# The final norm of a two-layer decoder taken by token rows in the banks of the expert sum

## The edit

In the last layer TensorE multiplies x by the identity into banks 0 to 3 after these are zeroed and before the expert sum starts there, so the banks end up with x plus the expert output, by token rows. For each half of the tokens ScalarE squares a row of 1,024 out of two banks and sums it with `accum_out`, and takes the root of a 128x1 column. VectorE inverts that column and multiplies the banks by it and by the gain, which now lies in SBUF as a row repeated on all partitions and is loaded by a broadcast DMA ahead of the last four weight loads. Each of four stores writes half of the rows of 128 tokens. The copies, the transposes, the add to x, the matmuls with ones and the scaling of before fall away in that layer.

```diff
--- before.py
+++ after.py
@@ -158,7 +158,6 @@
         lower_all = sb("lower_all", [P, DEPTH, HEADS])
         low = sb("low", [P, HEADS])
         oml = sb("oml", [P, HEADS])
-        gfin = sb("gfin", [P, KC])
         eps_pair = sb("eps", [P, 2])
         eps, spare = eps_pair[:, 0:1], eps_pair[:, 1:2]
         rinv = sb("rinv", [P, T])
@@ -257,6 +256,7 @@
         y_rows = part(0, NT, D)
         product = part(24576, T)
         low_half = part(24832, 2, T)
+        gfin = part(25344, D)
 
         lbp = part(P, DEPTH, HEADS)
 
@@ -296,6 +296,9 @@
         def tile_out(n):
             return bank[:, 4 + n % 2, 0:T]
 
+        def row_sum(t):
+            return bank[:, 2 * t:2 * t + 2, :].rearrange("p b n -> p (b n)")
+
         def wide_out(n):
             return bank[:, 4 + n % 2, :].rearrange("p (u t) -> p u t", u=2)
 
@@ -336,8 +339,7 @@
             for k in range(0, KC, 2):
                 sp.dma_start(x[:, k:k + 2, :], a["x"][:, k:k + 2, :]).then_inc(sem(f"x{k}_loaded"), 16)
             load(0, 1)
-            for dst, src in ((freq[:, :], a["c_freq"]), (ident[:, :], a["c_ident"]), (iota_f[:, :], a["c_iota"]),
-                             (gfin[:, :], a["gfin"])):
+            for dst, src in ((freq[:, :], a["c_freq"]), (ident[:, :], a["c_ident"]), (iota_f[:, :], a["c_iota"])):
                 sp.dma_start(dst, src).then_inc(sem("consts"), 16)
             load(0, 2)
             load(0, 3)
@@ -387,15 +389,20 @@
                 gate_tile(NK // GB - 1, 1)
                 refills(GROUPS - 3, (2, 3))
                 refills(GROUPS - 2)
+                if l + 1 == DEPTH:
+                    sp.dma_start(gfin, a["gfin"].partition_broadcast(P).rearrange("p a d -> p (a d)")
+                                 ).then_inc(sem("gfin_loaded"), 16)
                 refills(GROUPS - 1)
                 if l + 1 < DEPTH:
                     refills(GROUPS)
-            for k in range(0, KC, 2):
-                sp.wait_ge(sem("final"), k + 2)
-                sp.dma_start(a["out"][:, k:k + 2, :], h[:, k:k + 2, :]).then_inc(sem("stored"), 16)
-            sp.wait_ge(sem("stored"), KC // 2 * 16)
-
-        N_CONST = 4 * 16
+            for n in range(2 * NT):
+                sp.wait_ge(sem("final"), n + 1)
+                cols = slice(n % 2 * 512, n % 2 * 512 + 512)
+                sp.dma_start(a["out"][bass.ds(n // 2, 1), :, cols].rearrange("a p d -> (a p) d"), y_rows[:, n // 2, cols]
+                             ).then_inc(sem("stored"), 16)
+            sp.wait_ge(sem("stored"), 2 * NT * 16)
+
+        N_CONST = 3 * 16
 
 
         @block.gpsimd
@@ -825,6 +832,11 @@
                 ev("spread_free", BATCHES + 2, BATCHES)
                 for b in range(4):
                     pe.matmul(bank[:, b, :], zeros[:, :], bc(zeros[:, :], 1, 4), start=True, stop=True)
+                if l + 1 == DEPTH:
+                    for t in range(NT):
+                        for k in range(KC):
+                            pe.matmul(bank[:, 2 * t + k // 4, k % 4 * P:(k % 4 + 1) * P], x[:, k, t * P:(t + 1) * P],
+                                      ident[:, :], start=False, stop=True, skip_group_check=True)
 
                 def down(g, s, n, parity):
                     wait_tile(g, s)
@@ -847,17 +859,16 @@
                     for s in range(SLOTS):
                         down(G_TAIL + i, s, NK - AHEAD + i * SLOTS + s, s % 2)
 
-                pe.wait_ge(sem("up_free"), l * NK + NK + 2)
-                for t in range(NT):
-                    for k in range(KC):
-                        if k % 4 == 0:
-                            ev(f"y_out{t}{k // 4}")
-                        m = pe.transpose(bank[:, 4 + k // 2, (k % 2) * T + t * P:(k % 2) * T + (t + 1) * P],
-                                         y_rows[:, t, k * P:(k + 1) * P], ident[:, :])
-                        if t and k % 2:
-                            m.then_inc(sem("y_turned"), 1)
-
-            rms_pairs(DEPTH * SQUARES, 0)
+                if l + 1 < DEPTH:
+                    pe.wait_ge(sem("up_free"), l * NK + NK + 2)
+                    for t in range(NT):
+                        for k in range(KC):
+                            if k % 4 == 0:
+                                ev(f"y_out{t}{k // 4}")
+                            m = pe.transpose(bank[:, 4 + k // 2, (k % 2) * T + t * P:(k % 2) * T + (t + 1) * P],
+                                             y_rows[:, t, k * P:(k + 1) * P], ident[:, :])
+                            if t and k % 2:
+                                m.then_inc(sem("y_turned"), 1)
 
 
         @block.scalar
@@ -1298,8 +1309,20 @@
                     act.activation(y_rows[:, t, half * 512:(half + 1) * 512], bank[:, 2 * t + half, :], ACT.Copy
                                    ).then_inc(sem(f"y_out{t}{half}"), 1)
 
-                if l + 1 < DEPTH:
-                    split_next(GROUPS - 1, 2)
+                if l + 1 == DEPTH:
+                    for t in range(NT):
+                        if t == 0:
+                            ev("down_half", NK, NK)
+                        else:
+                            for s in range(SLOTS):
+                                used(act, l * GROUPS + GROUPS - 1, s)
+                        act.activation(square[:, 4 * t:4 * t + 4, :].rearrange("p k t -> p (k t)"), row_sum(t), ACT.Square,
+                                       accum_out=rsum[:, t:t + 1]).then_inc(sem("row_squared"), 1)
+                        act.wait_ge(sem("row_squared"), t + 1)
+                        act.activation(mx[:, t:t + 1], rsum[:, t:t + 1], ACT.Sqrt, bias=eps[:, :], scale=1.0 / D
+                                       ).then_inc(sem("row_rooted"), 1)
+                    continue
+                split_next(GROUPS - 1, 2)
                 ev("down_half", NK, NK)
                 y_out(0, 0)
                 y_out(0, 1)
@@ -1314,7 +1337,6 @@
                         squares(b - 1)
                 squares(KC // 2 - 1)
 
-            take_root(DEPTH * 3, 0)
 
 
         @block.vector
@@ -1389,16 +1411,6 @@
                 dve.wait_ge(sem("rooted"), n + 1)
                 dve.reciprocal(rinv[:, :], rinv[:, :]).then_inc(sem("inverted"), 1)
                 dve.wait_ge(sem("inverted"), n + 1)
-
-            def scaled(n, gain, done, then=None):
-                invert(n)
-                for k in range(KC):
-                    dve.scalar_tensor_tensor(h[:, k, :], x[:, k, :], gain[:, k:k + 1], rinv[:, :],
-                                             ALU.mult, ALU.mult).then_inc(sem(done), 1)
-                    if k and then:
-                        then(k - 1)
-                if then:
-                    then(KC - 1)
 
             chained = [0]
 
@@ -1949,10 +1961,19 @@
                     tail(i, False)
                 tail(N_TAIL // 4 - 1, True)
 
-                if l + 1 < DEPTH:
-                    link(dve.tensor_copy(small[:, :], smalls[:, l + 1, :]))
-                    for s in range(SLOTS - 1):
-                        low_whole(l * GROUPS + GROUPS, s)
+                if l + 1 == DEPTH:
+                    dve.wait_ge(sem("gfin_loaded"), 16)
+                    for t in range(NT):
+                        dve.wait_ge(sem("row_rooted"), t + 1)
+                        link(dve.reciprocal(mx[:, t:t + 1], mx[:, t:t + 1]))
+                        for half in range(2):
+                            cols = slice(half * 512, half * 512 + 512)
+                            dve.scalar_tensor_tensor(y_rows[:, t, cols], bank[:, 2 * t + half, :], mx[:, t:t + 1], gfin[:, cols],
+                                                     ALU.mult, ALU.mult).then_inc(sem("final"), 1)
+                    continue
+                link(dve.tensor_copy(small[:, :], smalls[:, l + 1, :]))
+                for s in range(SLOTS - 1):
+                    low_whole(l * GROUPS + GROUPS, s)
                 for s in range(SLOTS):
                     used(dve, l * GROUPS + GROUPS - 1, s)
                 dve.tensor_copy(y_rows[:, 1, 0:512], bank[:, 2, :]).then_inc(sem("y_out10"), 1)
@@ -1973,7 +1994,6 @@
                 if l + 1 < DEPTH:
                     fold_pairs(l + 1, link)
 
-            scaled(DEPTH * 3, gfin, "final")
 
 
 def kernel(x, mem, positions, ln_mix, w_in, lb_param, hgrn_norm, swa_sinks, w_br_hgrn, w_br_ret, w_br_swa, w_out,
@@ -2037,7 +2057,7 @@
         "pos": np.asarray(positions),
         "small": np.ascontiguousarray(small.transpose(1, 0, 2)),
         "lb": np.ascontiguousarray(by_chunk(lb_param).transpose(1, 0, 2)),
-        "gfin": by_chunk(ln_final),
+        "gfin": np.asarray(ln_final).reshape(1, D),
         "stream": stream,
         "keys": keys,
         **lay_constants(),
@@ -2046,8 +2066,8 @@
     aps = {n: nc.dram_tensor(f"in_{n}", v.shape, mybir.dt.from_np(v.dtype), kind="ExternalInput").ap()
            for n, v in arrays.items()}
     aps["gates"] = nc.dram_tensor("gates_dram", (CHUNKS, P, NK, CHUNK), F32, kind="Internal").ap()
```

(4 more changed lines are left out.)

## What the kernel has to compute

```python
SEQ, D_MODEL, DEPTH = 256, 1024, 2

def rmsnorm(x, g):
    xf = x.astype(jnp.float32)
    y = xf * lax.rsqrt(jnp.mean(xf * xf, axis=-1, keepdims=True) + EPS)
    if g is not None:
        y = y * g.astype(jnp.float32)
    return y.astype(x.dtype)
...
    for l in range(DEPTH):
        h = rmsnorm(x, ln_mix[l])
        ...                        # three token mixers, gates, projection
        x = x + mixed @ w_out[l]
        x = x + memory_cross_attention(rmsnorm(x, ln_xq[l]), rmsnorm(mem, ln_xkv[l]), w_xq[l], w_xk[l], w_xv[l], w_xo[l])
        x = x + peer_ffn(rmsnorm(x, ln_ffn[l]), peer_wq[l], peer_keys[l], peer_u[l], peer_v[l])

    return rmsnorm(x, ln_final)
```

## The kernel as it stood

| what | value |
|---|---|
| time, median of 3 | 2484.44 us (2483.84 to 2484.47) |
| profiled execution | 2484.94 us, span 2483.1 us |
| PE busy | 2429.6 us (98%) |
| DVE, ACT, POOL busy | 1644.3, 1322.1, 1100.0 us |
| chain that ended last | PE 89%, DVE 6%, ACT 3% |
| a ring load of 512 KB, issue to landing | 3.3 us |
| PE matmuls of the expert sum, L835 | 2048 of w_hi and 1024 of w_lo, 128x512 |

### Its profile

How to read it: one execution, slowest core, us unless ns; L and a number is a source line. 1 busy time by engine, 2 the same in 40 slices (tenths; PEclk the granted TensorE clock), 3 DMA queues, 4 the chain that set the end, 5 groups by cost and what they waited for, 6 DMA issues and landing times.

```text
span 2483.1 us, 44363 instructions
## 1 busy us (share of the span) xinstructions
PE 2429.6 (98%) x16080; PEld 2224.3 (90%) x16080; DVE 1644.3 (66%) x3213; ACT 1322.1 (53%) x2062; POOL 1100.0 (44%) x452
## 2 busy tenths in 40 slices
PE   9999999999999999999999999999999999999998
PEld 8999988999999888888798998889999998888886
DVE  7455733787995666777774566347789955567775
ACT  5575545455555555555545655555645555554554
POOL 5865766786675000000067667767867630000000
PEclk9999999999999999999999999999999999999999
DMA  6533554455767666777654335444556676677773
GB/s 230 174 131 118 169 178 137 156 183 186 247 231 253 219 203 224 242 244 244 203 181 161 128 128 170 168 151 155 183 197 242 238 253 205 214 233 235 236 244 131
DMA packets 186555, 485.58 MB, mean 196 GB/s; under 512 B 14400, under 2 KB 80960, under 8 KB 181824
## 3 DMA queue, kind: packets, MB, share of 16 engines
q1 hardware_dynamic: 179808, 442.74, 53.9%
q10 hardware_dynamic: 6624, 41.16, 4.8%
HBM read 449.24 MB, written 34.60 MB: 195 GB/s over the span
## 4 chain that ended last, share of the span: by engine, by line
PE 89%; DVE 6%; ACT 3%; issue 1%; POOL 0%; DMA 0%; SPq 0%; DVEq 0%; ACTq 0%
PE banks L835 28%; PE banks L476 13%; PE banks L478 13%; PE banks L477 13%; PE banks L781 5%; PE banks L505 5%; PE banks L811 3%; PE banks L782 2%; PE banks L506 2%; PE banks L645 1%; DVE arena L1658 1%; ACT w_hi L867 1%; PE banks L744 1%; PE banks L728 1%; PE banks L709 1%
## 5 line engine op out<-in xcount | busy, mean ns | idle before, releaser
L406 POOL TENSOR_TENSOR w_lo<-ring,w_hi 128x1024 fp32r<-128x1024 f32 x448 | 1099.8, 2465 | 918.8 <-ACT w_hi L867 918.2
L867 ACT ACTIVATE w_hi<-ring 128x1024 fp32r<-128x1024 f32 x776 | 817.1, 1056 | 413.2 <-PE banks L835 340.2
L476 PE MATMUL banks<-h_r,w_hi 128*128 128x256 f32 x2448 | 698.3, 285 | 0.9 <-ACT arena L942 0.5
L478 PE MATMUL banks<-h_r,w_lo 128*128 128x256 f32 x2448 | 694.0, 283 | 0.0
L477 PE MATMUL banks<-h_r,w_hi 128*128 128x256 f32 x2448 | 693.9, 283 | 0.0
L835 PE MATMUL banks<-w_hi,o_r 128*128 128x512 f32 x2048 | 559.9, 390 | 0.0
L476 PEld LDWEIGHTS banks<-h_r,w_hi 128*128 128x128 f32 x2448 | 471.0, 192 | 2.7 <-issue 1.8
L477 PEld LDWEIGHTS banks<-h_r,w_hi 128*128 128x128 f32 x2448 | 471.0, 192 | 0.5 <-issue 0.5
L478 PEld LDWEIGHTS banks<-h_r,w_lo 128*128 128x128 f32 x2448 | 470.8, 192 | 0.0
L835 PEld LDWEIGHTS banks<-w_hi,o_r 128*128 128x128 f32 x2048 | 380.0, 188 | 79.2
L1865 DVE TENSOR_TENSOR w_lo<-ring,w_hi 128x1024 fp32r<-128x1024 f32 x320 | 389.6, 1218 | 31.4 <-ACT w_hi L867 31.4
(11 more groups left out here) (293 smaller groups left out, 3482.8 us busy)
## 6 DMA issues: line engine op xcount, KB each, us to landing
ring<-in_stream SPq DMA_DIRECT2D x776, 512.0 KB, 3.3
gates_dram<-o_f ACTq DMA_DIRECT2D x32, 1024.0 KB, 5.5
o_f<-gates_dram SPq DMA_DIRECT2D x32, 1024.0 KB, 7.0
arena<-in_mem ACTq DMA_DIRECT2D x2, 1024.0 KB, 13.0
arena<-in_keys ACTq DMA_DIRECT2D x2, 1024.0 KB, 6.9
arena<-in_c_decay ACTq DMA_DIRECT2D x2, 768.0 KB, 5.8
x<-in_x SPq DMA_DIRECT2D x4, 256.0 KB, 5.7
out_dram<-arena SPq DMA_DIRECT2D x4, 256.0 KB, 2.3
```

Source lines behind the costliest of these rows:

```text
L406: pool.tensor_tensor(w_lo[:, s, :], ring[:, s, :], w_hi[:, s, :], ALU.subtract).then_inc(sem(f"low{s}"), 1)
L476: pe.matmul(out, lhs[0], rhs[0], start=first, stop=False)
L478: return pe.matmul(out, lhs[1], rhs[0], start=False, stop=last)
L867: act.activation(w_hi[:, s, :], ring[:, s, :], ACT.Copy).then_inc(sem(f"high{s}"), 1)
```

## On the chip

The edit hardly moved the run time (-0.32%).

The kernel after takes 2476.13 us (median of 8 runs, 2475.27 to 2477.98), the kernel before beside it 2483.88 us (2483.2 to 2485.89). The ratio is 0.9968, with a 95% interval of 0.9957 to 0.9979: 7.75 us faster, 0.3%. The profiled execution of after took 2476.34 us, with a span of 2474.6.

What follows compares the result with a forecast made beforehand. TensorE was taken to bound the kernel up to the end of the expert sum, with a serial tail of 15.5 us behind. Sum: 2484.4 - 9.4 (tail) + 3.5 (x matmuls) - 0.1 (start) = 2478.4 us, range 2476.8 to 2480.4.

Steps and rivals of the forecast that it cites:

- The tail: Serial work behind the last sum matmul, 15.5 us before; the new norm by token rows was to give back about 9.4 us.
- The chain of the first half: Norm of the first 128 tokens, which can begin at 2466.30 us and was to hide behind the second half's chain.
- The x matmuls: Sixteen f32 matmuls of 128 columns ahead of the last layer's sum, priced at 3.4 to 3.6 us, hidden by nothing.
- the ring's slack: Spare time in the ring of loads, where the 512 KB gain broadcast was to land and cost nothing.
- The rival: Broadcast delays the last four weight loads 12 us beyond slack, stalling TensorE in the sum: 2490 us; slower by over 0.2%: 0.03.
- the leaner start: Dropping the tiny gain load at the kernel's start may give 0.2 us; the sum counted 0.1.
- its starting point: Time of the kernel before, taken as 2484.4 us, from which the forecast terms were added and subtracted.

## Afterwards

### Why the prediction was off by 2.3 us

The kernel took 2476.13 us against 2483.88, where 2478.4 was forecast. The main cause of the 7.75 us is the norm by token rows. It cut the serial tail behind the expert sum, from the end of TensorE's last sum matmul to the end of the span, from 15.5 to 5.9 us.

- **The tail.** The forecast gave it 9.4 us back, by the square, root, reciprocal and two products of the second half of the tokens behind the last matmul. The traces show 9.6. The parts lay near the forecast: the square 1.02 us, its row sum 0.19, the root 0.30 instead of 0.20, the products 1.41 together instead of 1.24. From the last matmul of the sum to the last product it is 3.4 us, as forecast, with small misses to either side that cancel. The store behind them took 2.5 us instead of 2.75, and that is the 0.2 us. The chain of the first half did hide behind the second.
- **Which part did it.** With x brought into the banks but the old norm kept, the tail stayed at 15.5 us and the kernel took 2488.77 us against 2485.62 for the old kernel beside it. With the norm by rows but x left out of the sum, and so out of the output, the tail was 5.8 us. x in the banks is a precondition of the norm by rows and gives nothing itself.
- **The x matmuls.** The forecast priced sixteen f32 matmuls of 128 columns at 3.4 to 3.6 us, from eight of them elsewhere in the trace, and said that nothing hides them. They cost 3.57 us: the stretch from the zeroing of the banks to the end of the sum takes 444.64 us with them and 441.07 without them in otherwise the same kernel.
- **The broadcast of the gain.** The forecast had it land in the ring's slack. With it the stretch from the zeroing of the banks to the end of the sum is 444.64 us, and 444.65 in the kernel that has the x matmuls but no broadcast, so it cost nothing. The rival, that it would stall the last weight loads, fell. The broadcast landed 4.2 us after its issue, where ring loads take 3.3.
- **The step that failed.** The forecast added up -9.4, +3.5 and -0.1 for the leaner start, and put the rest of the way to the sum at nothing, without a reason beyond that its instructions were unchanged. But dropping the small tile of the old gain moved all later tiles by 32 bytes in each partition, the 107 KB arena (the large working tile) among them, and with the arena there TensorE runs through the same matmuls faster: 1176 instead of 1172 in the same 140 us of the first layer, and 201.52 us instead of 202.15 for the same 1,688 matmul records ahead of either layer's sum. That is 1.26 us, and each of eight kernels shows the one figure or the other by the place of its arena alone. With only the arena moved, the old kernel took 2482.08 us against 2484.58 (ratio 0.9991, interval 0.9982 to 1.0000). With the arena put back, the new kernel had a ratio of 0.9979 instead of 0.9968, 4.85 us under the old one instead of 7.75. These effects of 2.5 and 2.9 us are larger than 1.26, but the first is uncertain by 2 us to each side and the second by more; whether the place gives anything beyond the 1.26 us stays open.
- **The sum of the misses.** The forecast was 2.3 us too high. 0.5 of it is its starting point: it set out from 2484.4 us, and the old kernel beside the new one took 2483.88. The change itself was forecast at 6.0 us and came to 7.75. The tail's 9.6, the matmuls' 3.6 and the arena's 1.3 make 7.3; the last 0.5 us lies within the interval of the measurement, some 2.7 us to each side, and no run explains it.
- **The leaner start.** The forecast gave it 0.2 us, of which it took half. No run shows a gain from it: in the new kernel with the arena put back, which has the lean start, the pace was that of the old place. Its own share is under the scatter.

The Trainium skill's page "SBUF — State Buffer", section "Operand start alignment", says that an f32 operand may start at any multiple of 4 bytes. Both places of the arena are such. These runs add that two legal places differ in time by a tenth of a per cent of the kernel.

### What to carry to other kernels

Here a norm behind a matmul sum was 9.6 us cheaper in the layout in which the sum stands: there one ScalarE instruction squares and adds a whole row, the root and the reciprocal are one column wide, and each half of the rows can start when its banks are done. Where TensorE has no gap, as here, bringing the residual into that layout costs its full TensorE time, 3.6 us; set that against the serial tail. When a change adds or drops a tile, compare addresses as well as instructions, and test with the tile padded back before a tenth of a per cent is put down to the change.

### What the runs showed of the hardware

- The place of a large SBUF tile changed TensorE's pace by 0.34% in matmul-bound stretches, with the same instructions, clock and DMA share. The lower place was the faster one. The difference, 0.63 us of 202 in each layer, lies in the fifteen matmuls from the start of each batch that reads the arena, and in the expert sums, where TensorE reads nothing of it, it was at most 0.01 us in 441. Whether the cause is TensorE's own read or another engine's access at that moment isn't shown, and other offsets than 32 bytes weren't tried.
- In the kernels before and after, TensorE's granted clock fell to the lower of its two levels, 1.2 instead of 2.4 GHz, for a few microseconds three times ahead of the last layer's sum, each time around a wait of TensorE of about 4 us. Before, such a wait of 4.16 us ended at 1366.23 us. The length varied from one execution to the next, and two of the other kernels had a fourth drop near 1242 us. In windows of 25 us, before and after:

```profile
575.00:600.00 25.00, 21.09 (x166) 0.93 0.42 140
1360.00:1385.00 25.00, 20.84 (x152) 0.86 0.40 129
1805.00:1830.00 25.00, 21.09 (x164) 0.93 0.40 140
```

```profile
575.00:600.00 25.00, 21.09 (x159) 0.86 0.41 131
1360.00:1385.00 25.00, 20.84 (x158) 0.93 0.45 148
1805.00:1830.00 25.00, 21.09 (x166) 0.93 0.43 144
```

A mean of 0.93 is about 3.5 us at half clock (0.07 x 25 / 0.5), and 0.86 is 7 us. The two profiled executions had one long and two short drops each, at different places, so the total length of the drops doesn't explain the lead of 2.48 us. A drop that is longer by 3.5 us costs at most half of that, 1.7 us, and less where part of it falls into a wait: the same 204 matmuls around the third drop took 29.8 to 30.0 us in the three traces with a short drop there and 30.8 to 31.2 us in the five with a long one. So a drop moves a single execution by about 1 us, and that is part of the scatter between runs. The Trainium skill's page "TensorE: Matmul & The Clock Gate", section "What's actually happening", says that the lower level is the default and that activity releases it. The drops beside the waits agree with that.
